# A gated MLP split into an up phase and a down phase, with one 512-column pass for two of its three products

## What was changed

Up's activations are stored with high and low side by side (`hT_hl`), so that one matmul of 512 columns multiplies up's high weights by both: high by high goes to the first 256 columns of a PSUM bank, high by low to the second 256. A matmul of 256 columns adds low by high to the first half. Each channel block thus takes a whole bank, and a step four banks. A VectorE reduction over the two halves of two banks writes their sum to SBUF (`u_sum`), and all three convolution taps read it there. All 11 up steps come first, then all 11 down units; the gated products of all steps are kept in SBUF (`g_late` lies over buffers that only attention uses). The loops of the MLP become straight code.

```diff
-        hT_h = sb("hT_h", [P, KT, SEQ], F32R)
-        hT_l = sb("hT_l", [P, KT, SEQ], F32R)
+        hT_hl = sb("hT_hl", [P, KT, 2, SEQ], F32R)
...
+        with nc.sbuf_tensor("g_late", [P, 2, STEPS - EARLY, 2, SEQ], F32R) as g_late:
+            pass
...
+        u_sum = [a[:, H:H + 2, :] for a in (qk_sb, qk_moba)]
...
+                for s in range(STEPS):
                     for half in range(2):
+                        load_up(s, half)
+                    if s == 2 and layer + 1 < DEPTH:
+                        load_small(sp, layer + 1)
+                for s in range(STEPS):
+                    load(rows(w_down, 2 * s, 2), U_DOWN + s)
...
+                def taps(s, half):
+                    par = s % 2
+                    act.wait_ge(F["halves_summed"], base["halves_summed"] + 2 * s + half + 1)
+                    for j in range(2):
+                        f = s * 2 + half * FT + j
+                        act.activation(cv[par][:, 2 * half + j, :], u_sum[half][:, j, :],
+                                       ACT.Identity, bias=conv[:, 3, f:f + 1],
+                                       scale=conv[:, 2, f:f + 1]).then_inc(F["tap2"], 1)
+                def silu(s):
+                    g = cv[s % 2][:, 0:2, :]
+                    act.wait_ge(F["conv_done"], base["conv_done"] + s * 4 + 2)
+                    act.activation(g, g, ACT.Silu).then_inc(F["silu"], 1)
+                def product_high(s):
+                    act.wait_ge(F["prod"], base["prod"] + s + 1)
+                    act.activation(g_high(s), cv[s % 2][:, 0:2, :], ACT.Copy
+                                   ).then_inc(F["g_high"], 1)
+                act.wait_ge(F["conv_landed"], base["conv_landed"] + 16)
+                high(U_FFN + 2)
+                for s in range(STEPS):
+                    high(unit_up(s, 0) + 3)
+                    if s:
+                        product_high(s - 1)
+                    if s > 1:
                         act.wait_ge(F["g_low"], base["g_low"] + s - 1)
+                    taps(s, 0)
+                    high(unit_up(s, 1) + 3)
+                    silu(s)
+                    taps(s, 1)
+                product_high(STEPS - 1)
+                for u in range(U_DOWN + 3, U_GATE + 1):
+                    high(u)
...
-                def up(s, par, u, turn=0, first=False):
+                def up(s, half):
+                    slot, high = unit(unit_up(s, half))
+                    if half == 0:
+                        if s == 1:
+                            pe.wait_ge(F["x_mid"], base["x_mid"] + 4)
+                        elif s > 1:
+                            pe.wait_ge(F["halves_summed"], base["halves_summed"] + (s - 1) * 2)
+                    for j in range(2):
+                        bank = 4 * (1 - s % 2) + 2 * half + j
+                        o, o_l, both = ps[:, bank, 0:SEQ], ps[:, bank, SEQ:2 * SEQ], ps[:, bank, :]
+                        cols = [slice(k * 256 + j * P, k * 256 + (j + 1) * P)
+                                for k in range(KT)]
+                        if s == 0 and half == 0 and j == 0:
...
+                        for k, c in enumerate(cols):
+                            pe.matmul(both, wh[:, high, c], hT_hl[:, k], start=k == 0,
+                                      stop=False, skip_group_check=True)
+                            mm = pe.matmul(o, wl[:, slot, c], hT_h[:, k, :], start=False,
+                                           stop=k == KT - 1, skip_group_check=True)
+                    mm.then_inc(w_used, 1)
+                for s in range(STEPS):
                     for half in range(2):
-                        slot, high = unit(u + half, turn)
-                        if half == 0:
-                            if not (isinstance(s, int) and s < 1):
-                                pe.wait_ge(F["conv_done"], base["conv_done"] + (s - 1) * 4)
-                        for j in range(2):
-                            o = ps[:, 4 + 2 * par + half, j * 256:(j + 1) * 256]
-                            cols = [slice(k * 256 + j * P, k * 256 + (j + 1) * P)
-                                    for k in range(KT)]
...
-                            for k, c in enumerate(cols):
-                                mm = split_product(o, wh[:, high, c], wl[:, slot, c],
-                                                   hT_h[:, k, :], hT_l[:, k, :], k == 0,
-                                                   k == KT - 1)
-                        mm.then_inc(w_used, 1)
-                def down(s, par, u, first=False, last=False, turn=0):
+                        up(s, half)
+                pe.wait_ge(F["halves_summed"], base["halves_summed"] + 2 * (STEPS - 1))
+                for s in range(STEPS):
                     pe.wait_ge(F["g_low"], base["g_low"] + s + 1)
-                    if first:
-                        pe.wait_ge(F["x_mid"], base["x_mid"] + 4)
-                    wide(u, 2, 0, gT_h[:, par], gT_l[:, par], first, last,
-                         name="down_done" if last else None, turn=turn)
-                up(0, 0, unit_gate(0), first=True)
-                up(1, 1, unit_gate(1))
-                up(2, 0, unit_gate(2))
-                down(0, 0, unit_gate(2) + 2, first=True)
-                with pe.Fori(0, LOOPS) as turn:
-                    for j in range(2):
-                        s = LOOP_FROM + j
-                        up(turn * 2 + s, s % 2, unit_gate(s), turn)
-                        down(turn * 2 + (s - 2), s % 2, unit_gate(s) + 2, turn=turn)
-                down(STEPS - 2, 1, U_AFTER)
-                down(STEPS - 1, 0, U_AFTER + 1, last=True)
+                    wide(U_DOWN + s, 2, 0, g_high(s), g_low(s), s == 0, s == STEPS - 1,
+                         name="down_done" if s == STEPS - 1 else None)
...
-                def mlp(s, par):
-                    bank = 4 + 2 * par
+                def summed(s, half):
+                    bank = 4 * (1 - s % 2) + 2 * half
+                    unit_done(dve, layer, unit_up(s, half))
+                    dve.tensor_reduce(
+                        u_sum[half], ps[:, bank:bank + 2, :].rearrange("p j (a n) -> p j n a", a=2),
+                        AX.X, ALU.add).then_inc(F["halves_summed"], 1)
+                    dve.wait_ge(F["halves_summed"], base["halves_summed"] + 2 * s + half + 1)
+                def taps(s, half):
+                    par = s % 2
                     for tap, name, before in ((1, "tap1", "tap2"), (0, "conv_done", "tap1")):
                         d = 2 - tap
-                        for i in range(4):
-                            half, j = divmod(i, 2)
-                            f = bass.ds(s * 2 + (half * FT + j), 1)
+                        for j in range(2):
+                            i = 2 * half + j
+                            f = s * 2 + half * FT + j
                             o = cv[par][:, i, d:SEQ]
-                            dve.wait_ge(F[before], base[before] + s * 4 + (2 * half + 2 if tap else i + 1))
-                            stt(o, ps[:, bank + half, j * 256:j * 256 + SEQ - d],
-                                conv[:, tap, f], o, ALU.mult, ALU.add).then_inc(F[name], 1)
+                            dve.wait_ge(F[before], base[before] + s * 4 + i + 1)
+                            stt(o, u_sum[half][:, j, 0:SEQ - d], conv[:, tap, f:f + 1], o,
+                                ALU.mult, ALU.add).then_inc(F[name], 1)
+                def product(s):
+                    g = cv[s % 2][:, 0:2, :]
                     dve.wait_ge(F["silu"], base["silu"] + s + 1)
                     dve.wait_ge(F["conv_done"], base["conv_done"] + s * 4 + 4)
-                    g = cv[par][:, 0:2, :]
-                    tt(g, g, cv[par][:, 2:4, :], ALU.mult).then_inc(F["prod"], 1)
+                    tt(g, g, cv[s % 2][:, 2:4, :], ALU.mult).then_inc(F["prod"], 1)
+                def product_low(s):
                     dve.wait_ge(F["g_high"], base["g_high"] + s + 1)
-                    tt(gT_l[:, par], g, gT_h[:, par].bitcast(F32), ALU.subtract
+                    tt(g_low(s), cv[s % 2][:, 0:2, :], g_high(s).bitcast(F32), ALU.subtract
                        ).then_inc(F["g_low"], 1)
                 dve.wait_ge(F["conv_landed"], base["conv_landed"] + 16)
-                for s in range(LOOP_FROM):
-                    mlp(s, s % 2)
-                with dve.Fori(0, LOOPS) as turn:
-                    for j in range(2):
-                        mlp(turn * 2 + (LOOP_FROM + j), (LOOP_FROM + j) % 2)
-                add_to_x("down_done", U_AFTER + 1, "x_mlp")
+                for s in range(STEPS):
+                    summed(s, 0)
+                    if s:
+                        product_low(s - 1)
+                    taps(s, 0)
+                    summed(s, 1)
+                    taps(s, 1)
+                    product(s)
+                product_low(STEPS - 1)
+                add_to_x("down_done", U_GATE - 1, "x_mlp")
```

(134 more changed lines are left out.)

## The computation

```python
h = rms_norm(x, ffn_norm[i])
u = causal_depthwise_conv(h @ w_up[i], conv_w[i], conv_b[i])
x = x + (jax.nn.silu(u[..., :D_FF]) * u[..., D_FF:]) @ w_down[i]
```

## Where the time went without the edit

| | |
|---|---|
| time, median of 3 runs | 694.53 us (694.12 to 694.63) |
| the profiled execution's span | 692.2 us |
| busy: TensorE / VectorE / ScalarE / GpSimd | 678.4 / 350.9 / 398.5 / 394.0 us |
| share of TensorE in the chain that ended last | 88% |
| granted TensorE clock in the MLP's stretches | 1.00 |
| `wl` split on GpSimd (128x2048), from 200 to 300 us | 18 times, mean 4634 ns, idle before them 19.1 us |
| `wh` rounding on ScalarE (128x2048), same stretch | 18 times, mean 1911 ns |
| GpSimd busy, 200 to 240 us | 33.63 of 40 us |
| VectorE busy, 200 to 240 us | 10.91 of 40 us |
| ScalarE busy, 200 to 240 us | 19.63 of 40 us |

### Profiler output for the unedited kernel

One profiled execution on the slowest core, in us unless ns is written; L12 is line 12 of the kernel. 1 busy time (PEld: TensorE's weight loads), 2 busy tenths in 40 slices (PEclk: granted clock), 3 DMA queues, 4 the chain that ended last, 5 costly groups with the idle time before them and its releaser, 6 DMA issues.

```text
span 692.2 us, 11435 instructions
## 1 busy us (share of the span) xinstructions
PE 678.4 (98%) x4460; PEld 615.3 (89%) x4460; DVE 350.9 (51%) x575; ACT 398.5 (58%) x583; POOL 394.0 (57%) x214
## 2 busy tenths in 40 slices
PE   7999999999999999999999999999999999999997
PEld 5988988799999999998889889878999999999985
DVE  6867867745333333335378498666363333333333
ACT  5669764665555555555464887746645555555542
POOL 5423201159888888887830132013798777777781
PEclk9999999999999999999999999999999999999999
DMA  9952232655555555553395421153555555555411
GB/s 317 381 192 62 66 118 78 226 185 180 183 190 191 187 189 189 190 192 104 104 323 185 151 92 62 62 183 124 185 185 185 184 192 189 189 192 192 159 30 62
DMA packets 74436, 115.05 MB, mean 166 GB/s; under 512 B 2336, under 2 KB 58272, under 8 KB 74144
## 3 DMA queue, kind: packets, MB, share of 16 engines
q1 hardware_dynamic: 73248, 111.75, 48.2%
q10 hardware_dynamic: 1152, 2.81, 1.1%
HBM read 113.51 MB, written 1.05 MB: 166 GB/s over the span
## 4 chain that ended last, share of the span: by engine, by line
PE 88%; DVE 5%; ACT 4%; POOL 1%; issue 1%; DMA 1%; ACTq 0%; DVEq 0%
PE ps L905 24%; PE ps L906 24%; PE ps L907 23%; PE ps L919 2%; PE ps L994 2%; PE ps L1031 2%; PE ps L959 1%; DVE wl L1540 1%; PE ps L1014 1%; PE ps L985 1%; PE ps L1024 1%; POOL wl L438 1%; DVE wl L1811 1%; ACT pr L591 1%; PE ps L1192 1%
## 5 line engine op out<-in xcount | busy, mean ns | idle before, releaser
L438 POOL TENSOR_TENSOR wl<-raw,wh 128x2048 fp32r<-128x2048 f32 (+1 forms) x72 | 324.5, 4540 | 87.3 <-ACT wh L560 87.3
L560 ACT ACTIVATE wh<-raw 128x2048 fp32r<-128x2048 f32 (+1 forms) x102 | 185.7, 1829 | 113.2 <-PE ps L907 107.2
L905 PE MATMUL ps<-hT_h,wh 128*128 128x256 f32 x752 | 213.7, 284 | 0.4 <-DVE wl L1540 0.3
L907 PE MATMUL ps<-hT_h,wl 128*128 128x256 f32 x752 | 213.0, 283 | 0.0
L906 PE MATMUL ps<-hT_l,wh 128*128 128x256 f32 x752 | 212.9, 283 | 0.0
L905 PEld LDWEIGHTS ps<-hT_h,wh 128*128 128x128 f32 x752 | 144.4, 192 | 2.4 <-DVE wl L1540 1.1
L906 PEld LDWEIGHTS ps<-hT_l,wh 128*128 128x128 f32 x752 | 144.3, 192 | 0.7
L907 PEld LDWEIGHTS ps<-hT_h,wl 128*128 128x128 f32 x752 | 144.4, 192 | 0.0
L1843 DVE SCALAR_TENSOR_TENSOR pb<-ps,conv,pb 128x255 f32<-128x255 f32 (+1 forms) x96 | 39.7, 475 | 109.1 <-ACT pb L835 108.9
L425 POOL TENSOR_SCALAR st<-st 128x2 f32<-128x2 f32 (+3 forms) x26 | 9.3, 360 | 147.0 <-ACT lat L619 74.6
L1843 DVE SCALAR_TENSOR_TENSOR pt<-ps,conv,pt 128x255 f32<-128x255 f32 (+1 forms) x80 | 33.0, 475 | 97.1 <-ACT pt L835 97.0
(11 more groups left out here) (278 smaller groups left out, 947.1 us busy)
## 6 DMA issues: line engine op xcount, KB each, us to landing
raw<-w_up SPq DMA_DIRECT2D x44, 1024.0 KB, 5.1
raw<-w_down SPq DMA_DIRECT2D x22, 1024.0 KB, 4.9
raw<-w_in SPq DMA_DIRECT2D x16, 1024.0 KB, 9.5
raw<-w_o SPq DMA_DIRECT2D x6, 1024.0 KB, 4.8
raw<-ple_gate SPq DMA_DIRECT2D x6, 1024.0 KB, 4.9
raw<-w_in SPq DMA_DIRECT2D x4, 704.0 KB, 5.0
ng<-norm_gains ACTq DMA_DIRECT2D x2, 1024.0 KB, 6.5
raw<-w_o SPq DMA_DIRECT2D x4, 512.0 KB, 3.6
```

The source lines that it names most:

```text
L438: pool.tensor_tensor(wl[:, slot, 0:n], raw[:, slot, 0:n], wh[:, u % RING, 0:n].bitcast(F32), ALU.subtract).then_inc(ffn_l_made, 1)
L560: act.activation(wh[:, u % RING, c:n], raw[:, slot, c:n], ACT.Copy).then_inc(h_made, 1)
L905: pe.matmul(dst, a_h, b_h, start=start, stop=False, skip_group_check=True)
L907: return pe.matmul(dst, a_l, b_h, start=False, stop=stop, skip_group_check=True)
```

## On the chip

The kernel now needs 12.5% more time.

The changed kernel takes 781.17 us (median; 781.10 to 781.76), against 694.36 us for the kernel before: a ratio of 1.1252, with a 95% interval of 1.1238 to 1.1267. The forecast of 687 us was on the wrong side.

A forecast was written before the change was run, and what follows sets the result against it. TensorE was taken to bound the kernel; about 9 us saved on up's matmuls, less 1 to 2 us for VectorE's lag, took 694.36 us to a forecast of 687 us, range 684.5 to 693.

The forecast's parts named there:

- contention read as half speed: VectorE in up: subtraction of 0.69 or 1.42 us read as contention, so a tap may take up to about 0.85 us.
- The other side: Up: every VectorE instruction contended, 12.7 us a step against 11.5, VectorE sets the pace, near 712 us; slower: chance 0.13.
- TensorE was the bound before: MLP: TensorE's matmuls follow each other without a gap and bound the kernel where the change acts.
- the reductions: VectorE in up: two added reductions a step, 2 x 1.22 us, off the path while a step fits in 11.1 us.
- The gain: TensorE in up: 0.347 us a block in place of 0.360, 344 x 2 layers x 0.013 us, about 9 us.
- The order of the phases: MLP, up before down: down's matmuls stay as they are; 1 to 2 us off for lag, mostly at the turn.

## Looking back

### Why the prediction was wrong

**The main cause.** When the convolution taps read the sum of the halves from SBUF, both of their large operands lie in SBUF, and such a VectorE instruction stands still while a GpSimd instruction that reads SBUF is running. GpSimd splits weights with instructions of 4.6 to 5.1 us. In the changed kernel one tap of 0.47 us took up to 4.84 us, and the subtraction of 0.69 us took 3.83 us, so a step of the up phase took 15.29 us on VectorE, where TensorE would have taken 11.3. With GpSimd's splits replaced by fills that read nothing, and all else as in the change, the same tap took 0.48 us, a step 11.31 us, and the kernel 691.97 us in place of 781.17. On TensorE the 89 us lie in two places: up lasted 158.1 us a layer in place of 124.5, and down 73.3 and 72.1 us in place of 61.3, as VectorE's last steps, still late, kept the rounding of down's weights waiting. The Trainium skill, "SBUF — State Buffer", section "Who interferes with whom", says that a VectorE instruction with two SBUF inputs contends with a GpSimd instruction that reads SBUF and not with one that only writes it; the same page's section "Summary: rules for kernel authors" adds that the second one to issue is blocked entirely until the first finishes. By that rule the taps should stall under the splits and not under the fills; the traces agree, with 4.84 us and 0.48 us.

**The step that failed: contention read as half speed.** The prediction took the subtraction for the low part at 0.69 us in one parity of the steps and at 1.42 us in the other, read this as a slower rate while GpSimd is busy, and priced a tap at 0.85 us. But 1.42 us was a mean that no single subtraction had. The subtractions of the kernel before (shortest, median and longest in ns), and on VectorE's and GpSimd's timelines the long one of the first layer with the split beside it:

```profile
L1850 DVE TENSOR_TENSOR gT_l<-pb,gT_h x12: 691/693/695, 153.1 to 656.4; 128x512 fp32r<-128x512 f32 x12
L1850 DVE TENSOR_TENSOR gT_l<-pt,gT_h x10: 693/694/4345, 165.4 to 639.5; 128x512 fp32r<-128x512 f32 x10
```

```profile
165.42 4.34 DVE L1850 TENSOR_TENSOR gT_l<-pt,gT_h 128x512 fp32r<-128x512 f32 x1 [0.70 <-ACT gT_h L849]
```

```profile
164.11 5.10 POOL L438 TENSOR_TENSOR wl<-raw,wh 128x2048 fp32r<-128x2048 f32 x1
```

Twenty took 0.69 us and two, one in each layer, 4.34 us. The one shown started 1.3 us into a split and ended 0.55 us after it. So this is a wait for the end of GpSimd's instruction and no rate, and the kernel before had it in full, but seldom: its other subtractions met no split, and the product just before each of them (both operands in SBUF too) met only the end of one, at 1.45 to 1.59 us in 20 of 22 cases. Moved to other moments, the subtraction took 3.83 us in 20 of 22 cases in the changed kernel, and 4.70 us with the phases split and the taps on PSUM. With the splits cut in four, every tap on the gate half took 1.5 us and none over that, in place of one at 4.8, and the kernel took 740.25 us: the wait goes by GpSimd's instruction length.

**The other side was named, and priced too low.** The prediction's way to a slower kernel was that VectorE sets the pace of up, at 12.7 us a step (its terms add up to 12.6) and near 712 us in all. VectorE did set the pace, at 15.29 us. The stall also did what an average can't show: ScalarE's SiLU waits for the taps, the rounding of weights stands behind it, GpSimd's two splits then run back to back, and VectorE's next instructions with two SBUF operands meet each of them near its start.

**What was right.** TensorE was the bound before, and the reductions cost 1.21 us each, as priced. They are not the cause: with three matmuls into one place, a copy of 0.68 us in place of the reduction, and the taps on SBUF, the kernel took 771.58 us; with the taps on PSUM and no copy, 696.54 us.

**The gain was real and half the size.** The prediction took 0.013 us off each of 688 pairs, 9 us in all, from the spacings of 256- and 512-column matmuls that had only been seen among their own kind. Mixed in pairs they stood 0.353 us apart, not 0.347, and up lasted 124.50 us against 126.78 with three matmuls: 2 x 2.28 = 4.6 us. What sets the extra 0.006 us was not tried.

**The order of the phases was taken as free.** With that alone (taps on PSUM, three matmuls) the kernel was 0.37% slower than before (0.23 to 0.51%), with no wait of TensorE in up. The MLP of the first layer, from up's first matmul to the transposes for the gate, took 188.10 us against 187.11. Down's matmuls stood 0.233 us apart in most of the down phase, where those before stood 0.227. The difference goes with the buffer: the 48 matmuls on the products of the first two steps, kept where they were before (`gT_h`, `gT_l`), stood 0.227 us apart, and the 216 that read `g_late` 0.233, which makes 1.3 us a layer. Why `g_late` is slower is open; no run separated it. Gain and loss together, the kernel with the fills was only 2.0 us faster than the one before, where the prediction had over 7.

### What to carry to other kernels

Before moving an operand of a VectorE instruction from PSUM to SBUF, look at what GpSimd does then: if VectorE is left with two SBUF operands and GpSimd with long instructions that read SBUF, price each VectorE instruction at the rest of a GpSimd instruction, not at a fraction more. Where the mean of one instruction differs between two groups in the old trace, take it apart into single durations, and lay the long ones beside the other engine's start and end, before calling it a rate. And a spacing of matmuls seen in a uniform stream is only an estimate for a mixed one.

### What was not expected of the hardware

- A tap of 0.47 us took 4.84 us beside a split of 5.1 us, and a reduction that reads only PSUM kept its 1.21 us beside another.
- With quarter splits the engines took turns: the four taps of one half at 1.5 us each, GpSimd's pieces at 1.47 us on average, where a quarter of a split is 1.16. One long instruction delayed one tap, short ones delayed all four, and still the kernel ended 41 us lower than with whole splits.
- A GpSimd fill of 2048 columns (1.81 us) held up no VectorE instruction with two SBUF operands.
- In the changed kernel TensorE's mean granted clock fell from 1.00 to 0.91 or 0.92 in several stretches of up where TensorE had gaps, a mixture of its two levels, 2.4 and 1.2 GHz; VectorE set the pace there. In the first layer's down phase it cost time: after 6.6 us without a matmul, from 314.0 to 320.6 us, the clock was 0.50 (1.2 GHz) from 320 to 325 us while VectorE was idle, and the matmuls up to 326.3 us stood 0.43 us apart in place of 0.23, which adds some 2.3 us. With the fills, and with the taps on PSUM, it stayed at 1.00 in up and down.
